# Head norm of the second delta-rule mixer inside its output projection's stage, done by pairs of tiles

## The edit

- The stage `rwkv_norm` is gone. Its work is now in a class `RwkvNorm`, whose parts run at the head of each engine's list in the stage of `project_late`. A like class `SplitOutput` does the splitting of `nsa_o` for layer 0, tile by tile where it was by halves, with three matmuls on constants on PE meanwhile.
- Centring: DVE makes the matrix `identity - head_ones / 64` once, PE multiplies `y` by it, and the squares and the scaling read the result out of PSUM. Before, PE made sums and DVE subtracted them from `y`.
- The root is taken from PSUM with scale and bias in the activation; before, DVE first made the variance. The sqrt table is loaded at the head of the stage.
- Scaling, gain, bias and bonus, gate, high part and low part are done by pairs of tiles; the gain is a pass of its own (two `tensor_scalar` for each pair).
- The first three weight chunks are multiplied together, tile by tile, each pair of tiles as soon as its parts are ready; the other five chunks follow as before. Banks and the bank of the sum are moved for layer 1.

```diff
-def project_late(k, src, gain, parts):
+class SplitOutput:
+    def ready(self, t):
+        return t + 1
+    def tensor(self, pe, S):
+        keep_warm(self.k, pe, 3, 3)
+    def scalar(self, act, S):
+        for t in range(KT):
+            act.activation(self.parts.high[:, t, :], self.src[:, t, :], ACT.Copy).then_inc(S["high_ready"], 1)
+    def vector(self, v, S, own):
+        for t in range(KT):
+            v.wait_ge(S["high_ready"], t + 1)
+            v.tensor_tensor(self.parts.low[:, t, :], self.src[:, t, :], self.parts.high[:, t, :].bitcast(F32),
+                            ALU.subtract).then_inc(S["parts_ready"], 1)
+
+class RwkvNorm:
+    def ready(self, t):
+        return t // 2 + 1
...
+    def tensor(self, pe, S):
+        k, y = self.k, self.k.xn
+        pe.wait_ge(S["centre_ready"], 1)
+        for t in range(KT):
+            last = pe.matmul(k.ps[:, t // 2, T * (t % 2):T * (t % 2) + T], self.centre[:, :], y[:, t, :],
+                             start=True, stop=True)
+            if t % 2:
+                last.then_inc(S["centred"], 1)
+        for t in range(KT):
+            pe.wait_ge(S["head_squares"], t // 2 + 1)
+            last = pe.matmul(k.ps[0:RW_HEADS, 4, 0:T], k.head_select(t), self.squares[:, t, :],
+                             start=t == 0, stop=t == KT - 1)
+        last.then_inc(S["square_sums"], 1)
+        pe.wait_ge(S["inverses"], 1)
+        for t in range(KT):
+            last = pe.matmul(k.ps[:, 4 + t // 2, T * (t % 2):T * (t % 2) + T],
+                             self.spread[0:RW_HEADS, 2 * t:2 * t + 2, :].rearrange("p h n -> p (h n)"),
+                             self.norm[0:RW_HEADS, 1, :], start=True, stop=True)
+            if t % 2:
+                last.then_inc(S["spread_out"], 1)
+
+    def scalar(self, act, S):
+        k, m, y, norm = self.k, self.m, self.k.xn, self.norm
+        for q in range(4):
+            pair = slice(2 * q, 2 * q + 2)
+            act.wait_ge(S["centred"], q + 1)
+            act.activation(self.squares[:, pair, :], self.bank(q), ACT.Square).then_inc(S["head_squares"], 1)
+        act.wait_ge(S["square_sums"], 1)
+        act.activation(norm[0:RW_HEADS, 0, :], k.ps[0:RW_HEADS, 4, 0:T], ACT.Sqrt, bias=k.eps(640)[0:RW_HEADS, :],
+                       scale=1.0 / RW_DIM).then_inc(S["head_roots"], 1)
+        for t in range(KT):
+            act.activation(m["bonus"][:, t, :], m["bonus"][:, t, :], ACT.Identity, bias=k.column("l1_lnx_b_2", t))\
+               .then_inc(S["biased"], 1)
+        for q in range(4):
+            pair = slice(2 * q, 2 * q + 2)
+            act.wait_ge(S["gated"], q + 1)
+            act.activation(self.parts.high[:, pair, :], y[:, pair, :], ACT.Copy).then_inc(S["high_ready"], 1)
+
+    def vector(self, v, S, own):
+        k, m, y, norm = self.k, self.m, self.k.xn, self.norm
+        v.scalar_tensor_tensor(self.centre[:, :], k.const("head_ones"), -1.0 / RW_DIM, k.const("identity"),
+                               ALU.mult, ALU.add).then_inc(S["centre_ready"], 1)
+        own.did(make_spread(k, v, self.spread))
+        v.wait_ge(S["head_roots"], 1)
+        own.settle()
+        v.reciprocal(norm[0:RW_HEADS, 1, :], norm[0:RW_HEADS, 0, :]).then_inc(S["inverses"], 1)
+
+        def scaled(q):
+            v.wait_ge(S["spread_out"], q + 1)
+            for t in (2 * q, 2 * q + 1):
+                own.did(v.tensor_scalar(y[:, t, :], self.bank(q)[:, t % 2, :], k.column("l1_lnx_g_2", t), None, ALU.mult))
+            own.settle()
+            pair = slice(2 * q, 2 * q + 2)
+            v.tensor_tensor(y[:, pair, :], y[:, pair, :], self.bank(4 + q), ALU.mult).then_inc(S["scaled"], 1)
+
+        def gated(q):
+            pair = slice(2 * q, 2 * q + 2)
+            v.wait_ge(S["scaled"], q + 1)
+            v.wait_ge(S["biased"], 2 * q + 2)
+            own.did(v.tensor_tensor(y[:, pair, :], y[:, pair, :], m["bonus"][:, pair, :], ALU.add))
+            own.settle()
+            v.tensor_tensor(y[:, pair, :], y[:, pair, :], m["g"][:, pair, :], ALU.mult).then_inc(S["gated"], 1)
+
+        def low(q):
+            pair = slice(2 * q, 2 * q + 2)
+            v.wait_ge(S["high_ready"], q + 1)
+            v.tensor_tensor(self.parts.low[:, pair, :], y[:, pair, :], self.parts.high[:, pair, :].bitcast(F32),
+                            ALU.subtract).then_inc(S["parts_ready"], 1)
+
+        scaled(0); gated(0); scaled(1); low(0); gated(1); scaled(2); low(1); gated(2); scaled(3); low(2); gated(3); low(3)
+
+def project_late(k, gain, parts, make, banks=(0, 1, 2, 3), sum_bank=4):
...
             @block.scalar
             def _(act):
-                for part in halves:
-                    act.activation(parts.high[:, part, :], src[:, part, :], ACT.Copy).then_inc(S["high_ready"], 1)
                 act.activation(table_load[:, :], k.const("ones")[:, 0:1], ACT.Sqrt)
+                make.scalar(act, S)
+                k.w.round_high(act, first)
...
             @block.tensor
             def _(pe):
-                for i in range(KT):
+                make.tensor(pe, S)
+                first_three = [k.w.arrived(pe) for _ in range(3)]
+                for t in range(KT):
+                    pe.wait_ge(S["parts_ready"], make.ready(t))
+                    for i, tiles in enumerate(first_three):
+                        last = product(pe, k.ps[:, banks[i], 0:T], tiles[:, t, :], parts[:, t, :],
+                                       start=t == 0, stop=t == KT - 1)
+                        if t == KT - 1:
+                            last.then_inc(k.w.used, 1)
+                for i in range(3, KT):
                     if i >= 4:
                         pe.wait_ge(S["tile_out"], i - 3)
-                    tiles = k.w.arrived(pe)
...
+                    feature_tiles(k, pe, banks[i % 4], parts, k.w.arrived(pe))
...
-            rwkv_norm(k, m, parts)
-            project_late(k, None, "l1_mix_post_g_2", parts)
+            project_late(k, "l1_mix_post_g_2", parts, RwkvNorm(k, late, m, parts), banks=(0, 1, 4, 5), sum_bank=2)
```

More of the change, by code:

```diff
@@ L49 @@
 LORA, GATE_LORA = 64, 128
-LNX_EPS = 64e-5
+LNX_EPS = 640 * EPS
 NEG = -1e30
@@ L66 @@
 HEAD_SELECT = 64
-EPS_AT = {1: 48, 4: 49}
+EPS_AT = {1: 48, 4: 49, 640: 50}
 COLUMNS = [("g_mix", 8), ("g_cross", 8), ("g_mem", 8), ("g_peer", 8), ("g_final", 8),
@@ L518, in _, with __init__ @@
                 v.reciprocal(k.token_scale[:, :], root[:, :])
-def project_late(k, src, gain, parts):
+class SplitOutput:
+    def __init__(self, k, src, parts):
+        self.k, self.src, self.parts = k, src, parts
+    def ready(self, t):
[10 more added lines that the diff above has]
+                            ALU.subtract).then_inc(S["parts_ready"], 1)
@@ new lines, with __init__, bank @@
+class RwkvNorm:
+    def __init__(self, k, ctx, m, parts):
+        self.k, self.m, self.parts = k, m, parts
+        sb = lambda name, *shape: k.sbuf(ctx, name, *shape)
+        self.squares, self.spread = sb("head_squares", KT, T), sb("spread", RW_HEADS, RW_DIM)
+        self.norm, self.centre = sb("norms", 2, T), sb("centre", P)
+    def ready(self, t):
+        return t // 2 + 1
+    def bank(self, q):
+        return self.k.ps[:, q, :].rearrange("p (k n) -> p k n", k=2)
+    def tensor(self, pe, S):
[61 more added lines that the diff above has]
+                            ALU.subtract).then_inc(S["parts_ready"], 1)
+        scaled(0)
+        gated(0)
+        scaled(1)
+        low(0)
+        gated(1)
+        scaled(2)
+        low(1)
+        gated(2)
+        scaled(3)
+        low(2)
+        gated(3)
+        low(3)
@@ L524, in project_late @@
+def project_late(k, gain, parts, make, banks=(0, 1, 2, 3), sum_bank=4):
     S, stale = k.stage()
     first = k.w.taken
-    halves = (slice(0, 4), slice(4, 8)) if src is not None else ()
     with ExitStack() as ctx:
@@ L537, in _ @@
             def _(act):
-                for part in halves:
-                    act.activation(parts.high[:, part, :], src[:, part, :], ACT.Copy).then_inc(S["high_ready"], 1)
                 act.activation(table_load[:, :], k.const("ones")[:, 0:1], ACT.Sqrt)
+                make.scalar(act, S)
+                k.w.round_high(act, first)
                 for i in range(KT):
                     act.wait_ge(k.w.used, first + i + 1)
-                    act.activation(squares[:, i, :], k.ps[:, i % 4, 0:T], ACT.Square).then_inc(S["squares_ready"], 1)
+                    act.activation(squares[:, i, :], k.ps[:, banks[i % 4], 0:T], ACT.Square).then_inc(S["squares_ready"], 1)
                     if i < KT - 1:
@@ L546, in _ @@
                 act.wait_ge(S["sum_ready"], 1)
-                act.activation(root[:, :], k.ps[:, 4, 0:T], ACT.Sqrt, bias=k.eps(), scale=1.0 / D)\
+                act.activation(root[:, :], k.ps[:, sum_bank, 0:T], ACT.Sqrt, bias=k.eps(), scale=1.0 / D)\
                    .then_inc(S["root_ready"], 1)
@@ L551, in _ @@
             def _(pe):
-                for i in range(KT):
+                make.tensor(pe, S)
```

(15 more changed lines are left out.)

## What the kernel has to compute

```python
# y: (1, 256, 16, 64) out of the delta rule; bonus, g: (1, 256, 1024)
mean, var = y.mean(-1), y.var(-1)                       # for each head
y = ((y - mean) * lax.rsqrt(var + 64e-5)).reshape(B, S, 1024) * lnx_g + lnx_b
out = ((y + bonus) * g) @ w_o                           # 1024 x 1024
x = x + rmsnorm_2(out, post_g)
```

## Baseline

| | before |
|---|---|
| time, median of 3 runs | 2667.65 us |
| profiled execution, own time | 2683.36 us |
| span of the profiled execution | 2681.6 us |
| PE busy | 2246.5 us, 84% |
| DVE busy | 1678.4 us, 63% |
| ACT busy | 995.5 us, 37% |
| granted TensorE clock, mean | 0.905 |
| HBM read | 505.72 MB, 189 GB/s over the span |

### One profiled run, no edit

The page is one execution under the profiler, slowest core; times in us unless marked ns, Lnnn a source line. Parts: engine busy times, 40 slices in busy tenths (PEclk is TensorE's granted clock), DMA queues, the critical chain, the costliest instruction groups (busy, mean ns, idle before and its releaser), DMA issues. The chain is left out here.

```text
span 2681.6 us, 40785 instructions
## 1 busy us (share of the span) xinstructions
PE 2246.5 (84%) x16014; PEld 1854.5 (69%) x16014; DVE 1678.4 (63%) x3193; ACT 995.5 (37%) x1899; POOL 562.6 (21%) x553
## 2 busy tenths in 40 slices
PE   8966798876676676767999989999999694997998
PEld 8966697822232232322899986999999583886998
DVE  7675656665556556554666665766766748656666
ACT  5641434532223232232444434444544442003443
POOL 0000000776666566565000000000000003000000
PEclk9978899997888888898999977999999896998999
DMA  5420253698998999898355520455455331001553
GB/s 204 160 95 1 95 167 103 232 363 341 383 367 344 354 355 373 328 383 342 109 180 184 176 95 16 150 181 188 144 188 182 117 111 46 3 3 56 176 186 118
DMA packets 140317, 509.43 MB, mean 190 GB/s; under 512 B 15968, under 2 KB 16608, under 8 KB 139744
## 3 DMA queue, kind: packets, MB, share of 16 engines
q1 hardware_dynamic: 65824, 237.32, 27.0%
q0 software_dynamic: 73728, 268.47, 26.0%
q10 hardware_dynamic: 576, 1.05, 0.1%
HBM read 505.72 MB, written 1.05 MB: 189 GB/s over the span
## 5 line engine op out<-in xcount | busy, mean ns | idle before, releaser
L1602 PE MATMUL ps<-v_rows,subkeys 128*128 128x512 f32 x1024 | 518.3, 663 | 227.9 <-issue 134.2
L216 PE MATMUL ps<-moving_high,weights_high 128*128 128x256 f32 x2224 | 638.2, 287 | 32.4 <-DVE moving_low L1297 13.5
L182 ACT ACTIVATE weights_high<-weights 128x1024 fp32r<-128x1024 f32 x436 | 460.4, 1059 | 546.6 <-PE ps L218 414.3
L190 DVE TENSOR_TENSOR weights_low<-weights,weights_high 128x1024 fp32r<-128x1024 f32 x419 | 513.8, 1228 | 204.8 <-ACT weights_high L182 200.9
L217 PE MATMUL ps<-moving_low,weights_high 128*128 128x256 f32 x2224 | 633.0, 285 | 0.0
L218 PE MATMUL ps<-moving_high,weights_low 128*128 128x256 f32 x2224 | 632.5, 284 | 0.0
L1602 PEld LDWEIGHTS ps<-v_rows,subkeys 128*128 128x128 f32 x1024 | 212.0, 213 | 533.0 <-issue 532.9
L216 PEld LDWEIGHTS ps<-moving_high,weights_high 128*128 128x128 f32 x2224 | 430.3, 193 | 36.6 <-issue 36.0
L1762 DVE CUSTOM_DVE_ANT_0 u_rows<-u_rows,ps 128x1024 f32<-128x1024 f32 x256 | 306.5, 1218 | 216.5 <-DMA u_rows<-in_peer_u,experts 178.3
L217 PEld LDWEIGHTS ps<-moving_low,weights_high 128*128 128x128 f32 x2224 | 430.3, 193 | 0.5
L218 PEld LDWEIGHTS ps<-moving_high,weights_low 128*128 128x128 f32 x2224 | 430.0, 193 | 0.0
(11 more groups left out here) (540 smaller groups left out, 3304.4 us busy)
## 6 DMA issues: line engine op xcount, KB each, us to landing
weights<-in_l_ffn SPq DMA_DIRECT2D x264, 512.0 KB, 4.1
weights<-in_w_in SPq DMA_DIRECT2D x44, 512.0 KB, 3.9
weights<-in_l_in SPq DMA_DIRECT2D x24, 512.0 KB, 3.8
weights<-in_l_rkv SPq DMA_DIRECT2D x24, 512.0 KB, 3.5
weights<-in_w_ckv SPq DMA_DIRECT2D x16, 512.0 KB, 3.5
weights<-in_w_pq SPq DMA_DIRECT2D x16, 512.0 KB, 3.5
weights<-in_w_up_pair SPq DMA_DIRECT2D x8, 512.0 KB, 3.5
weights<-in_w_mix_out SPq DMA_DIRECT2D x8, 512.0 KB, 3.4
```

The lines of the kernel that those rows point to most:

```text
L182: act.activation(self.high[:, c % SPLIT, :], self.raw[:, c % RING, :], ACT.Copy)\
L190: v.tensor_tensor(self.low[:, c % SPLIT, :], self.raw[:, c % RING, :], self.high[:, c % SPLIT, :].bitcast(F32), ALU.subtract).then_inc(sel ...
L216: pe.matmul(out, lhs.high, rhs.high, start=start, stop=False)
L1602: last = pe.matmul(k.ps[:, 2 * tb + half, :], diagonal[:, i % DIAGONALS, :], v_rows[:, i % V_RING, 512 * half:512 * half + 512], start=i < ...
```

## A guess before measuring

From about 2424.9 us DVE was to set the pace, with PE under it; the fourth chunk ends 10.7 us earlier, less 1 to 2 us for the clock, plus 0 to 1 us from layer 0: 2657.5 us, range 2653.5 to 2662.5.

## Timing with the edit

Run time stayed within half a per cent, down by 0.47%.

The changed kernel took 2658.07 us, median of five runs (2653.84 to 2661.49), beside 2670.47 us for the kernel before, five runs (2666.30 to 2674.83). The ratio is 0.9953 with a 95% interval of 0.9935 to 0.997: between 8 and 17 us less, 12.4 by the medians.

What follows compares the result with a forecast made beforehand.

Steps and rivals of the forecast that it cites:

- TensorE multiplies nothing for 20 us around the norm: Layer 1, chain from squares to projection: PE multiplies nothing for 20 us of it before the projection starts at 2443.0 us.
- The sums of squares would not come earlier, since they follow the centring matmuls on TensorE: Layer 1's norm: dropping DVE's subtraction saves nothing; sums of squares end at 2420.25 us; making the centring matrix costs 0.4 us.
- Without the variance pass and with the table load off the path the reciprocal would end 1.8 us earlier: Layer 1's norm: variance pass and 1.28 us table load leave the path; reciprocal ends near 2423.0 instead of 2424.8 us.
- VectorE would begin after 1.8 us of the spreading, 7.1 us earlier than before: Layer 1: spreading takes 1.8 us a pair, 7.19 in all; DVE begins near 2424.9 and not at 2432.05 us.
- Passes of 3.7 us a pair, 14.8 us in all, 4 us more than before: Layer 1, DVE: two narrow and four wide passes a pair, 3.7 us with waits, 14.8 in all against 10.7 before.
- The three chunks finish 2.1 us after the last low part, the fourth, already split, follows at once: Layer 1's projection: 18 matmuls a pair, 2.1 us at full clock; last pair ends near 2442.5, fourth chunk near 2445.3 us.
- 1 to 2 us might go to the clock, since TensorE waits between pairs: Layer 1's projection: PE waits between pairs, so some 1 to 2 us of the gain may go to the clock.
- Layer 0's projection would gain 0 to 1 us, the table load ahead of the split eating what the smaller pieces save: Layer 0's projection: the table load now ahead of the split eats what smaller pieces save; 0 to 1 us gained.
- The strongest way to slower: Piecemeal work keeps PE at half clock through eight chunks and two of the next stage, 5.1 us each, not 2.8: 2676 us.

## Review

### Why the prediction was right, and where its terms were off

Forecast were 2657.5 us, range 2653.5 to 2662.5, and faster by over 0.2% with a chance of 0.88; measured were 2658.07 us, ratio 0.9953 (0.9935 to 0.997).

The main cause of the gain is that TensorE multiplies while VectorE still norms. With the products held back until all parts were ready, and everything else of the change left in, the stretch from the delta rule to the late norm took 55.0 us instead of 46.2 (57.9 before the change), and the kernel's ratio to the one before was 0.9991 (0.9965 to 1.0016), no longer clear of 1, though this interval and the changed kernel's just overlap. Counted from VectorE's first scaling, holding the products back cost 7.9 us. The second large part is that the first scaling waits for one pair's inverses and not for four: with that wait put back alone the stretch took 51.7 us, 4.9 to 5.5 us more. These two are worth 14.2 us by the first pair of traces (8.1 and 6.1; a second execution of the changed kernel has 5.5 in place of the 6.1), and 4.0 us of it are paid back in longer passes on VectorE. The clock by itself is a small part: the kernel before with matmuls on constants added, so that its projection started at full clock, gained 1.4 us in this stretch, and that belongs to the 8.1.

Step by step:

- *TensorE multiplies nothing for 20 us around the norm.* Misread: in the trace before it idles 4.58 us ahead of the spreading and 11.05 us ahead of the projection, 15.6 us, with 7.2 us of spreading between them. No term of the sum rests on the 20 us.
- *The sums of squares would not come earlier, since they follow the centring matmuls on TensorE.* Right: they end 7.9 us after the delta rule's last add, 7.6 before. The centring matrix took 0.29 us, 0.4 with its start. Centring by a matmul gains nothing by itself.
- *Without the variance pass and with the table load off the path the reciprocal would end 1.8 us earlier.* Right: 10.2 us into the stretch instead of 12.1. The table load of 1.28 us now lies under the centring matmuls. No run took the pieces of this step apart. The Trainium skill ("ScalarE activation tables: per-element evaluation and per-set limits", section "What a function is on this engine") puts one table load at 1283 ns, and the trace agrees with 1.28 us.
- *VectorE would begin after 1.8 us of the spreading, 7.1 us earlier than before.* It began 1.2 us after the spreading in one execution and 1.8 us in another, 7.9 and 7.3 us earlier than before. The step assumed half clock for all of the spreading, and the first pair may still get the full one.
- *Passes of 3.7 us a pair, 14.8 us in all, 4 us more than before.* Measured 14.7 us, with a wide pass at 0.69 us and two narrow ones at 0.87 together. But the sum did not use this figure: from VectorE's start at 2424.9 to the last low part at 2440.4 it has 15.5 us, 0.7 too many.
- *The three chunks finish 2.1 us after the last low part, the fourth, already split, follows at once.* Right: 2.3 us, and the fourth chunk's first product came at 2431.28, directly behind. The expected 10.7 us at the fourth chunk's end were about 12 (it ended 31.3 us after the delta rule's last add, 43.3 before): 0.8 because the passes began earlier than forecast, 0.7 from the 15.5 us, less 0.2 for the last pair.
- *1 to 2 us might go to the clock, since TensorE waits between pairs.* This term was mis-sized: it cost nothing beyond the half clock in the spreading, which the forecast had already counted. The first products did run at half clock until about 2424.6, for 5 us, but under VectorE's passes, and when the last low part came the clock was full, in both executions. That it cost nothing holds as long as VectorE sets the pace: with the gain moved to ScalarE the passes fell from 14.7 to 11.7 us and the stretch only by 1.7 us, because TensorE, at half clock for its first 3.8 us of products, then came last. The Trainium skill ("TensorE: Matmul & The Clock Gate", section "Back-to-back issue gap") gives formulas for the gap of isolated matmuls; worked out for 256 columns they are an estimate of 213 ns at the low clock and 109 ns at the high one. The trace of the kernel after agrees at the low clock with 213 ns (13 gaps from 2421.41 to 2424.18) and is longer at the high one, 117 ns (9 gaps from 2424.88 to 2425.93), where a weight load goes with each matmul; the measured figure is the one to count with.
- *Layer 0's projection would gain 0 to 1 us, the table load ahead of the split eating what the smaller pieces save.* The first half is right: the first product came 2.7 us after the last attention output in both kernels. But the stretch fell by 1.6 us, since the step left out what the three matmuls on constants do. Before, TensorE idled 3.05 us, resumed, and fell to half clock 1 us later for the rest of the first chunk. With matmuls in that gap it kept 1.00 throughout. The kernel before with only such matmuls added there (five where the change has three) gained 1.5 us.

The clock in layer 0, first the timeline row of the projection's first product in the kernel before, then its busy times:

```profile
1663.38 0.36 PE L216 MATMUL ps<-moving_high,weights_high 128*128 128x256 f32 x1 [3.05 <-DVE moving_low L574]
```

```profile
1663.00:1664.00 1.00, 0.62 (x5) 0.65 (x6) 1.00 (x2) 1.00 (x1) 0.00 (x0) 1.00 0.00 0
...
1665.00:1666.00 1.00, 1.00 (x7) 1.00 (x7) 0.00 (x0) 0.00 (x0) 0.00 (x0) 0.50 0.08 16
```

And the kernel after, first the timeline row of its matmuls on constants, then its busy times:

```profile
1650.03 1.53 PE L343 MATMUL ps<-consts 128*128 128x256 f32 x6 [0.62 <-PEq L2315]
```

```profile
1653.00:1654.00 1.00, 1.00 (x11) 1.00 (x10) 1.00 (x4) 0.94 (x4) 0.00 (x0) 1.00 0.00 0
1654.00:1656.00 2.00, 2.00 (x19) 2.00 (x18) 0.60 (x2) 0.00 (x0) 0.00 (x0) 1.00 0.04 8
```

In 1 us the kernel before fits 7 matmuls where the kernel after fits 11: that is what 0.50 and 1.00 mean for the work.

The strongest way to slower, half clock through all eight chunks and into the next stage, did not come: the clock was back after 5 us of products. It came nearest with one chunk under the passes instead of three, where TensorE idled 1.7 us before each of the first three pairs and stayed at half clock for 13 us after its first product: that stretch took 52.1 us.

That the forecast lies 0.6 us from the measured median is partly chance. The forecast gain was 10.2 us from 2667.65; the traces show 13.3 (11.7 and 1.6) and, with the second execution, 12.7. The start of the passes, their length in the sum, the clock's term and layer 0 all erred to the same side, some 3 us together, and the median of the kernel before rose from 2667.65 to 2670.47 us with two more runs, which covers most of that. The timed difference of 12.4 us has an interval of 9 us and can't tell 10 from 13; what is called shown here rests on the stretches.

### What to carry to other kernels

Where a chain of passes on VectorE stands between two stages of TensorE, look first for products that can run under it piece by piece; taking several weight chunks together for each piece (three here) is what fills TensorE, and it was worth it although VectorE's passes grew from 10.7 to 14.7 us. Let a consumer wait for the first pair of a producer's results, not for the last: that was worth 5 to 6 us here. Measure such a change from one fixed event to another inside the trace, since the time ahead of it can differ by more than the change is worth.

### What the runs showed of the hardware

- In the kernel before the clock stayed at 0.50 through the 7.2 us of the spreading, in which TensorE was busy throughout with matmuls that fill 16 rows of the array. In the same kernel with 128-row matmuls on constants directly behind the spreading it came back to 1.00 some 5.8 us after their start. Whether the rows decide, or a longer spreading would have brought it back too, was not tested.
- The clock can fall after TensorE has resumed: in layer 0 of the kernel before it idled for 3.05 us at 1.00, resumed at 1663.38, and fell about 1 us later. In layer 1 with the merged stage it idled 2.33 us before the spreading, and over six traces the clock fell 0.1 to 2.5 us after it had resumed. From one trace such an edge can't be placed better than that.
- The same instructions ahead of the change reached layer 0's last attention output at 1635.6 to 1663.4 us in the eight traces, 28 us apart, with no edit ahead of it. Where that time goes was not followed; it is more than the change is worth, and it enters every timed run.
